# First attention's step order: forget, selected, sliding per pair of heads, in place of all forget steps first

**Profile.** One profiled execution on the slowest core, in us unless ns is written; L12 is line 12 of the kernel. 1 busy time (PEld: TensorE's weight loads), 2 busy tenths in 40 slices (PEclk: granted clock), 3 DMA queues, 4 the chain that ended last, 5 costly groups with the idle time before them and its releaser, 6 DMA issues.

```text
span 791.5 us, 11744 instructions
## 1 busy us (share of the span) xinstructions
PE 754.3 (95%) x4204; PEld 588.1 (74%) x4204; DVE 531.1 (67%) x706; ACT 458.4 (58%) x680; POOL 179.2 (23%) x185
## 2 busy tenths in 40 slices
PE   3999999999999999999999969999999999999994
PEld 3978789767788889888898854577777777777763
DVE  4535369588782546532363289589998898899986
ACT  4445663487784235532352152478787887877862
POOL 2900023000000101000000010035555544455312
PEclk9999999999999999999999999999999999999998
DMA  9833531000305424532103759999999999999962
GB/s 296 208 115 110 162 104 58 1 2 2 144 18 173 147 82 152 200 128 104 54 2 106 292 189 363 367 378 385 383 380 367 376 379 372 375 382 382 380 213 106
DMA packets 61903, 166.90 MB, mean 211 GB/s; under 512 B 8224, under 2 KB 36192, under 8 KB 49576
## 3 DMA queue, kind: packets, MB, share of 16 engines
q1 hardware_dynamic: 56376, 150.69, 51.5%
q0 software_dynamic: 4480, 12.48, 6.7%
q10 hardware_dynamic: 1008, 3.21, 1.1%
HBM read 153.44 MB, written 12.85 MB: 210 GB/s over the span
## 4 chain that ended last, share of the span: by engine, by line
PE 91%; DVE 3%; ACT 3%; issue 1%; DMA 0%; POOL 0%; POOLq 0%; ACTq 0%; DVEq 0%
PE ps L1949 23%; PE ps L1951 22%; PE ps L1950 22%; PE ps L2209 3%; PE ps L2159 2%; PE ps L2251 2%; PE ps L2398 2%; PE ps L2237 2%; PE ps L2070 2%; PE ps L2140 1%; PE ps L2137 1%; PE ps L2378 1%; PE ps L2320 1%; PE ps L2141 1%; DVE tok L1376 1%
## 5 line engine op out<-in xcount | busy, mean ns | idle before, releaser
L1356 DVE TENSOR_TENSOR wlo<-raw,whi 128x2048 fp32r<-128x2048 f32 x30 | 68.7, 2291 | 90.6 <-ACT whi L890 90.6
L1949 PE MATMUL ps<-whi,mhi 128*96 128x512 f32 (+1 forms) x276 | 109.4, 396 | 2.0 <-DVE mlo L1881 1.2
L1951 PE MATMUL ps<-whi,mlo 128*96 128x512 f32 (+1 forms) x276 | 108.8, 394 | 0.0
L1950 PE MATMUL ps<-wlo,mhi 128*96 128x512 f32 (+1 forms) x276 | 108.2, 392 | 0.0
L1364 DVE TENSOR_TENSOR wlo<-arena,whi 128x2048 fp32r<-128x2048 f32 x39 | 89.3, 2290 | 18.9 <-ACT whi L903 18.9
L746 POOL TENSOR_SCALAR stat<-stat 128x1 f32<-128x1 f32 x18 | 11.6, 642 | 364.5 <-ACT tok L909 215.2
L903 ACT ACTIVATE whi<-arena 128x2048 fp32r<-128x2048 f32 x39 | 74.7, 1916 | 24.8 <-PE ps L1951 24.8
L890 ACT ACTIVATE whi<-raw 128x2048 fp32r<-128x2048 f32 x30 | 57.3, 1911 | 54.2 <-PE ps L1951 54.1
L1949 PE MATMUL ps<-whi,ahi 128*128 128x512 f32 (+1 forms) x192 | 71.1, 370 | 4.8 <-DVE wlo L1356 4.8
L1949 PE MATMUL ps<-ahi,whi 128*128 128x512 f32 x192 | 75.6, 394 | 0.0
L1951 PE MATMUL ps<-ahi,wlo 128*128 128x512 f32 x192 | 74.8, 390 | 0.0
(11 more groups left out here) (391 smaller groups left out, 1689.4 us busy)
## 6 DMA issues: line engine op xcount, KB each, us to landing
arena<-in_exp_w_gate SPq DMA_DIRECT2D x30, 1024.0 KB, 17.4
arena<-in_exp_w_up SPq DMA_DIRECT2D x17, 1024.0 KB, 17.1
raw_a<-in_exp_w_down SPq DMA_DIRECT2D x16, 1024.0 KB, 18.4
raw<-in_exp_w_up SPq DMA_DIRECT2D x15, 1024.0 KB, 5.0
arena<-in_exp_w_down SPq DMA_DIRECT2D x9, 1024.0 KB, 25.6
raw<-in_exp_w_down SPq DMA_DIRECT2D x7, 1024.0 KB, 17.6
raw<-in_w_in SPq DMA_DIRECT2D x5, 1024.0 KB, 6.4
raw<-in_w_in SPq DMA_DIRECT2D x10, 512.0 KB, 6.9
```

The costliest lines, as they stand in the source:

```text
L1356: v.tensor_tensor(wlo[:, n % SPLIT, :], raw[:, n % RAW, :], whi[:, n % SPLIT, :].bitcast(F32), ALU.subtract).then_inc(lo_done, 1)
L1949: mm(out_, ahi_, bhi_, start=first, stop=False)
L1950: mm(out_, ahi_, blo_, start=False, stop=False)
L1951: return mm(out_, alo_, bhi_, start=False, stop=last)
```

**Starting point.**

| | us |
|---|---|
| median of 3 runs | 794.27 |
| lowest, highest | 793.6, 794.35 |
| the profiled execution's own time | 793.41 |
| its span in the profile | 791.5 |

**Computes.**

```python
h = rms_norm(x, mix_norm_g[l])
(qa, ka, va, fa, ub, qc, kcm, vcm, ksl, vsl, kwn, vwn, gl) = jnp.split(h @ w_in[l], pts, axis=-1)
o_a = fox_attention(qa, ka, va, fa, fox_forget_b[l])         # forget: 6 heads of 64, causal
o_b = pool_mixer(ub, pool_w[l], pool_scale[l])
o_c = nsa_attention(qc, kcm, vcm, ksl, vsl, kwn, vwn, gl, ...) # 6 heads, 2 key/value heads
x = x + jnp.concatenate([o_a, o_b, o_c], axis=-1) @ w_out[l]
...
o = gb[..., 0:1] * o_c + gb[..., 1:2] * o_s + gb[..., 2:3] * o_w   # in nsa_attention
```

**Patch.** The loop over kinds and pairs gives forget, selected, sliding for pair 0, then for pair 1, then for pair 2, in each half. `cmp_after` names the first step of each half (0 and 9) in place of the third (2 and 11). What is worked out in each step stays as it is; the numbers of groups and banks, the waits and SyncE's `last_fox` follow from the lists that are built here: the last forget step is step 15 in place of step 11.

```diff
--- before.py
+++ after.py
@@ -401,7 +401,7 @@
                 self.units, self.kinds, self.group, self.spot = [], [], [], []
                 groups_ = 0
                 for big, small in (TILES_A[0:2], TILES_A[2:4]):
-                    for kind, p in [("f", p) for p in range(FOX_H // 2)] + [(b, p) for p in range(NSA_H // 2) for b in "sw"]:
+                    for kind, p in [(b, p) for p in range(FOX_H // 2) for b in "fsw"]:
                         h = 2 * p
                         self.units += [(big, kind, (h,), big + 1), (big, kind, (h + 1,), big + 1),
                                        (small, kind, (h, h + 1), small + 1)]
@@ -411,9 +411,7 @@
                         groups_ += kind != "s"
                 self.n = len(self.kinds)
                 self.njobs = 2 * self.n
-                half_ = self.n // 2
-                fox = FOX_H // 2
-                self.cmp_after = {fox - 1: TILES_A[0:2], half_ + fox - 1: TILES_A[2:4]}
+                self.cmp_after = {0: TILES_A[0:2], self.n // 2: TILES_A[2:4]}
                 self.n_turned = 3 * self.n + 2
 
             def three_of(self, j):
```

**Effect.** Run time stayed within half a per cent, up by 0.33%.

The changed kernel takes 796.36 us (median of 21 runs, 794.04 to 798.32); the kernel before, run beside it, 793.52 (21 runs, 793.03 to 794.55). The ratio is 1.0033, 95% interval 1.0025 to 1.0042, or 2.6 us with an interval of 2.0 to 3.3 (the medians differ by 2.8): slower. The changed kernel's runs fall into three heaps: five at 794.0 to 794.5, twelve at 795.8 to 797.2, four at 797.5 to 798.3. The profiled execution took 798.01 (span 796.1), so it belongs to the last.

The account below looks back on a forecast made before the run. TensorE was taken as the bound: +3.2 for the new wait, -1.2 for the old one and 0 for the rest make +2.0 us, on a median of 794.27 a forecast of 796.3, range 794.3 to 798.8.

Parts of the forecast that it names:

- TensorE is the bound, and its waits arrive whole: First attention: only changes to PE's waiting reach the end time, in full; changes to ACT or DVE alone cost nothing.
- The compressed transposes of the first half: Moved to turn 1, where PE waits 3.2 us for ACT's copy; the old 1.2 us wait goes, net +2.0.
- Nothing is given back: Later course of attention: the 2.0 us loss stays, because PE has no other wait that could shrink.
- Those of the second half: Compressed transposes moved from turn 12 to turn 10: the wait stays 1.1 us, no change taken.
- The output halves: Values waiting for DVE's low half of the group before, eleven times: 0 taken, 2.6 us at the dearest.
- SyncE: Reload of x released later, near 230, with transfers ending 15 us ahead of their first reader: cost 0.
- The clock: Granted clock through the 3.2 us standstill: assumed to hold, 0 taken, with 2.3 us kept for the range.
- The rival: Clock falls to half rate in the longer first wait: 2.3 us on top of +2.0, giving 798.6; chance 0.14.
- if the clock dips after 164: Sign of being wrong: a granted-clock dip after the first compressed transposes, where 1.00 was expected from 158 to 172.
- The gap does not grow: Rival: ACT's first copy starts near 161.5, so the new wait equals the old; net 0, 794.3; chance 0.14.
- the output waits show: Rival: the 0.2 us cover before the values goes in the mixed order, +2.0 + 2.6, 798.9; chance 0.06.
- The order spreads the heavy steps: Rival: mixing step kinds gives ACT slack and closes both waits at the compressed transposes, -2.3, 792.0; chance 0.06.

Follow-up runs that it names:

- e5: Kernel before, old order, with the compressed transposes after the same steps but issued at the end of PE's turn, behind the values: 791.34 us, ratio 0.9972.
- e3: Changed kernel with DVE's maxima of step 1 put ahead of the two pooled outputs: 793.48 us, ratio 1.0002.
- e9: Changed kernel with 8 spare identity matmuls put into PE's first standstill at the compressed transposes: 794.99 us, ratio 1.0018.
- e10: Changed kernel with compressed transposes after steps 1 and 10, behind the values, and step 1's maxima ahead of the pooled outputs: 791.89 us, ratio 0.9981.
- e1: Changed kernel with the compressed transposes one step later in each half: 795.64 us, ratio 1.0032.
- e4: Kernel before, old order, with only the compressed transposes moved to after steps 0 and 9: 794.57 us, ratio 1.0018.

**Why the prediction was right, and what in it was not.**

**TensorE is the bound, and its waits arrive whole.** Right. Each experiment that changed PE's waits moved the time with them: -2.2 us for e5, whose two waits of 1.2 and 1.1 went.

**The compressed transposes of the first half.** Right, to 0.05 us: 3.2 was the forecast, 3.17 came, and L2167 starts 163.48 - 162.82 = 0.66 behind the start of ACT's copy, as assumed. On this execution's scale, which starts 0.65 earlier, the forecast of 164.13 is 163.48, the figure that the trace has. Two smaller terms were off and cancel in the length of the wait: the selected step's scores take 1.71 us and not 1.83, and the idle time counts from the end of the ten transposes, 1.26 us behind their start, and not from 1.10. That it is DVE's two pooled outputs that hold ACT's copy is shown by e3. The rows of ACT and DVE:

```profile
162.82 1.10 ACT L1118 ACTIVATE work<-ps 128x512 f32<-128x512 f32 x2
```

```profile
158.75 1.41 DVE L1669 SCALAR_TENSOR_TENSOR alo<-ps,pscale_t,ahi 128x512 fp32r<-128x512 f32 x2 [3.51 <-ACT ahi L1057]
160.07 1.61 DVE L1613 TENSOR_REDUCE nmax<-ps 128x1 f32<-128x512 f32 x3
```

**Nothing is given back.** Right: with the clock kept up (e9), attention is +1.88 where the waits say +2.0.

**Those of the second half.** Right in the wait, 1.12 us, unchanged. It stands at 209.11 where near 207 was forecast; the clock's loss ahead of it, 2.6, less the earlier start, 0.65, makes 1.9 of these 2.1 us.

**The output halves.** Right: no wait at L2207 or L2195.

**SyncE.** Right. SyncE's timeline has the reload of x at 231.88, where near 230 was forecast, and nobody waits for it:

```profile
231.88 1.76 SPq L649 DMA_DIRECT2D arena<-in_x  x4
```

**The clock: the step that failed.** It said "I take 0, the nearer of the two in length". In five profiles of five the clock fell at the standstill of 3.2 us, and cost 1.3 or 2.6 us each time; by their mean clock, the five runs of the lowest heap went without. The rival's price, 2.3, was of the right size, and its chance of 0.14 was far too low. The prediction's own sign of being wrong, "if the clock dips after 164", came, and attention's last values start 3.94 us later, not 2. What I had counted against it, that PE works densely up to the wait, did not keep it up. The Trainium skill's rule (TensorE: Matmul & The Clock Gate, "Why this matters for your kernels"), to keep idle gaps between bursts of matmuls short, held here against my reading of the rows. The five profiles agree with it, at 3.2 us.

**Why the number held all the same.** The forecast of 796.3 was 2.0 us of waits upon a base of 794.27, the median of three runs. Over 21 runs the base is 793.52, 0.75 lower. The waits alone would have ended at 795.5; the clock makes up the rest, 796.36 - 795.5 = 0.8 us of median, or 1.4 by the comparison with e9. The near hit in the median is two errors of opposite sign. What the forecast had right is the wait.

**The rivals.** "The gap does not grow" and "the output waits show" are refuted by the waits above. "The order spreads the heavy steps" is refuted for the order itself: PE was busy for nearly all of the steady turns in either order, and e10 with its early wait cut does not get below e5. The Trainium skill's advice of interleaving (Perfetto Trace Analysis, "Optimization Strategy") finds nothing to win here. That PE is the busiest engine in each kind of turn is true of the steady turns only: in the two turns of the kernel before in which PE waits, ACT is busier (turn 3: 5.63 us against 4.91; turn 12: 5.31 against 4.80), and there it is the place of the transposes that decides (e5), not the order.

**What stays open**: why the half level lasts 3.4 us in one execution and 6.8 in another (in the three long falls it began 0.8 to 1.0 us ahead of PE's resuming, in the two short ones 0.2 to 0.4 us); why the lowest heap went without; and whether the clock falls in some runs of e1 and e4, whose waits of 2.4 and 2.3 us left it at 1.00 in the one profile of each. The three slowest runs of each have a mean clock of 0.988 or 0.990, which would allow it and does not show it.

**What to carry to other kernels.**

When a step is moved in a software pipeline, look for the instruction whose buffer is freed by another engine, and compute when that engine frees it at the new place; at a pipeline's start that engine is late, and an edit of order can put TensorE ahead of it. Work that needs nothing of the late engine, here the values, is best issued ahead of the waiting instruction: this took out the wait of the second half in either order, and in the old order that of the first half too. A wait of TensorE that grows past those seen to be harmless is to be priced with the clock's fall behind it, and the base of a forecast is a term with an error of its own.

**What the runs showed of the hardware that was not expected.**

The granted clock fell to the 1.2 GHz level at a standstill of 3.2 us in five profiles of five, though by their mean clock of 0.992 five of the 21 runs went without a fall; it stayed at 1.00 through a standstill of 2.35 us (e1) and one of 2.32 us (e4), in one profile each. It then stayed at half level for 3.4 or 6.8 us, with nothing between in these five, and this alone makes attention 1.3 us longer in one execution than in another of the same kernel. Eight spare matmuls ahead of the end of the wait kept it at 1.00 (e9).
